# Attention weights of the last two units turned through DRAM, sends moved to ScalarE, first mean after the last score step

**Profiler page.** How to read it: one execution, slowest core, us unless ns; L and a number is a source line. 1 busy time by engine, 2 the same in 40 slices (tenths; PEclk the granted TensorE clock), 3 DMA queues, 4 the chain that set the end, 5 groups by cost and what they waited for, 6 DMA issues and landing times.

```text
span 1188.4 us, 17185 instructions
## 1 busy us (share of the span) xinstructions
PE 1172.8 (99%) x5576; PEld 958.5 (81%) x5576; DVE 691.3 (58%) x1046; ACT 449.6 (38%) x801; POOL 821.4 (69%) x597
## 2 busy tenths in 40 slices
PE   8999999999999999999999999999999999999997
PEld 5887788788878887788888878887888798868886
DVE  6777327733762376687658652565257434749843
ACT  6436423551464146200253463246315632550011
POOL 4787378628862985679749863985498548857781
PEclk9999999999999999999999999999999999999998
DMA  6346734653374337564244383538253815485622
GB/s 235 106 116 183 218 107 116 214 169 124 97 242 140 124 108 258 199 250 158 80 162 133 93 281 99 157 118 255 90 161 115 266 63 159 141 256 221 227 75 71
DMA packets 81933, 189.70 MB, mean 160 GB/s; under 512 B 10080, under 2 KB 34400, under 8 KB 81504
## 3 DMA queue, kind: packets, MB, share of 16 engines
q1 hardware_dynamic: 59088, 144.74, 37.8%
q10 hardware_dynamic: 22800, 44.39, 12.1%
HBM read 134.57 MB, written 37.75 MB: 145 GB/s over the span
## 4 chain that ended last, share of the span: by engine, by line
PE 84%; DVE 4%; ACT 3%; DMA 3%; issue 3%; ACTq 1%; POOL 1%; DVEq 0%; SPq 0%; POOLq 0%
PE proj L1264 47%; PE proj L1373 10%; PE score L1507 4%; PE turn L1507 4%; PE mbank L1437 2%; PE obank L1437 2%; PE obank L1507 2%; PE mbank L1507 2%; DMA big<-big 2%; DVE six L1113 2%; PE proj L1282 1%; PE score L1431 1%; PE score L1430 1%; ACT six L829 1%; ACT six L822 1%
## 5 line engine op out<-in xcount | busy, mean ns | idle before, releaser
L530 POOL TENSOR_TENSOR wl<-raw_w,wh 128x512 fp32r<-128x512 f32 x350 | 496.5, 1439 | 35.5 <-POOL wh L521 31.7
L521 POOL TENSOR_SCALAR wh<-raw_w 128x1024 fp32r<-128x1024 f32 x176 | 215.7, 1226 | 276.1 <-PE proj L1373 98.2
L1264 PE MATMUL proj<-hh,wh 128*128 128x512 f32 x1016 | 401.5, 395 | 0.5 <-DVE big L1199 0.5
L1264 PE MATMUL proj<-hh,wl 128*128 128x512 f32 x1016 | 395.9, 390 | 0.0
L1264 PE MATMUL proj<-hl,wh 128*128 128x512 f32 x1016 | 395.5, 389 | 0.0
L1264 PEld LDWEIGHTS proj<-hh,wh 128*128 128x128 f32 x1016 | 190.8, 188 | 42.6 <-issue 3.2
L1264 PEld LDWEIGHTS proj<-hl,wh 128*128 128x128 f32 x1016 | 190.9, 188 | 40.9 <-issue 1.9
L1264 PEld LDWEIGHTS proj<-hh,wl 128*128 128x128 f32 x1016 | 190.7, 188 | 40.3
L644 ACT ACTIVATE six<-big 128x512 f32<-128x512 f32 x23 | 14.4, 627 | 195.9 <-DVE big L1199 192.4
L1034 DVE TENSOR_TENSOR group<-big,group 128x512 f32<-128x512 f32 x24 | 37.5, 1613 | 72.2 <-ACT big L742 71.9
L829 ACT ACTIVATE six<-six,rs 128x512 f32<-128x512 f32 x96 | 68.0, 716 | 29.9 <-DVE rs L1106 28.9
(11 more groups left out here) (253 smaller groups left out, 1909.7 us busy)
## 6 DMA issues: line engine op xcount, KB each, us to landing
raw_w<-weights SPq DMA_DIRECT2D x174, 512.0 KB, 3.8
big<-turn_scratch SPq DMA_DIRECT2D x160, 128.0 KB, 3.4
gate_scratch<-gstage ACTq DMA_DIRECT2D x48, 256.0 KB, 4.9
turn_scratch<-pair_spare SPq DMA_DIRECT2D x24, 512.0 KB, 3.3
six<-gate_scratch ACTq DMA_DIRECT2D x16, 768.0 KB, 4.7
big<-big ACTq DMA_DIRECT2D x64, 128.0 KB, 3.6
yh<-yh ACTq DMA_DIRECT2D x64, 128.0 KB, 2.4
turn_scratch<-w SPq DMA_DIRECT2D x16, 512.0 KB, 5.1
```

The lines of the kernel that those rows point to most:

```text
L521: pool.tensor_scalar(wh[:, slot, :, :], src, 1.0, 1.0, ALU.mult, ALU.mult).then_inc(pool_high.sem, 1)
L530: ins = pool.tensor_tensor(wl[:, slot, half, :], src[:, half, :], wh[:, slot, half, :].bitcast(F32), ALU.subtract)
L1264: last = pe.matmul(dst, a[:, slot, k, :], b[:, k, :], start=(k == 0 and a is wh and b is hh), stop=(k == KT - 1 and a is wl))
```

**Old kernel.**

| | before |
|---|---|
| time of the runs, median | 1189.3 us |
| profiled execution: time, span | 1190.19 us, 1188.4 us |
| TensorE busy | 1172.8 us (99%) |
| VectorE busy | 691.3 us (58%) |
| ScalarE busy | 449.6 us (38%) |
| GpSimd busy | 821.4 us (69%) |
| DMA | 189.70 MB, mean 160 GB/s |
| granted TensorE clock, mean | 0.997 |

**Reference program.**

```python
h = rms_norm(x, norm_g)
proj = einsum('bsd,dc->bsc', h, w_in)           # q, k, v, gates of A, B, C and the merge gates
o_a = gla(fwd) + flip(gla(bwd))                 # A: gated linear attention, 4 heads
y_a = rms_norm(o_a, gla_norm_g) * silu(a_g)
w = softmax(q1 k1) - lam * softmax(q2 k2)       # B: differential attention, 4 heads
y_b = rms_norm(w @ v_b, diff_norm_g) * (1 - lam_init) * silu(b_g)
y_c = merged_dilated_windows(q_c, k_c, v_c) * silu(c_g)   # C: 8 heads, masked softmax
z = einsum('bsgw,gwd->bsgd', stack(y_a, y_b, y_c), w_branch)
x = x + sum(sigmoid(merge) * z, axis=2) @ w_out
```

**Change tried.** All twelve units are turned on VectorE and go through DRAM, as six pairs. ScalarE issues all six sends; SyncE keeps the loads and the returns. The transposes on TensorE and the copies on VectorE are gone. The first `mean_of` stands behind `scores(7)`; the last values wait for the third step of ScalarE's chain (the logarithm that reads `mbank`) in place of the finished inverse roots. The returns 0, 1, 2 follow the loads 13, 14, 15 as before.

```diff
-BY_DRAM = 10
-BY_PE = list(range(BY_DRAM, UNITS))
-PAIRS = BY_DRAM // 2
+PAIRS = UNITS // 2
...
-            def send(G, m):
-
-                sp.wait_ge(*turned_32.at(G, 2 * m + 2))
-                sp.dma_start(turned_d[m, :, :], pair_buffer(m)[:, :, :].rearrange("p n s -> p (n s)")).then_inc(sent[m].sem, 16)
...
-                        if j == 13:
-                            send(L * NG + i, 0)
-                            bring(L * NG + i, 0)
-                        if j == 14:
-                            send(L * NG + i, 1)
-                            send(L * NG + i, 2)
-                            bring(L * NG + i, 1)
-                        if j == 15:
-                            send(L * NG + i, 3)
-                            bring(L * NG + i, 2)
-                    send(L * NG + i, 4)
+                        if j >= 13 and j < 16:
+                            bring(L * NG + i, j - 13)
                     bring(L * NG + i, 3)
                     bring(L * NG + i, 4)
+                    bring(L * NG + i, 5)
...
+                    def send(m):
+
+                        act.wait_ge(*turned_32.at(G, 2 * m + 2))
+                        act.dma_start(turned_d[m, :, :], pair_buffer(m)[:, :, :].rearrange("p n s -> p (n s)")).then_inc(sent[m].sem, 16)
+
                     def exp(j):
                         act.wait_ge(*max_ready.at(G, j + 1))
                         if j >= 4:
                             act.wait_ge(*turned_32.at(G, unit_of(j - 4) + 1))
+                            if j in (6, 10, 13, 15):
+                                send((6, 10, 13, 15).index(j))
...
                     scale(10)
+                    send(4)
                     scale(11)
+                    send(5)
...
-                        if u < BY_DRAM:
-                            turn_32(u)
-                            turn_32(u + 1)
+                        turn_32(u)
+                        turn_32(u + 1)
...
                     inverse(10)
+                    turn_32(10)
                     inverse(11)
+                    turn_32(11)
...
-                    turned(10)
-                    turned(11)
...
+                    scores(7)
                     mean_of(mbank, 1)
-                    scores(7)
                     fill(8)
                     pe.wait_ge(*y_read.at(G, 1))
                     pe.wait_ge(*back_b.at(G, 2 * 64))
                     values((in_eighths(obank[:, :]), slice(P, 2 * P), [keys_of(wt, k) for k in range(QB)]))
-                    fill(3)
-                    turn_weights(10)
-                    turn_weights(11)
-                    fill(4)
+                    fill(7)
...
-                    pe.wait_ge(*r_done.at(G, 1))
-                    pe.wait_ge(*back_c.at(G, (PAIRS - 2) * 64))
-                    pe.wait_ge(*wt_ready.at(G, len(BY_PE)))
+                    pe.wait_ge(*act_grp.at(G, 3))
+                    pe.wait_ge(*back_c.at(G, 4 * 64))
```

More of the change, by code:

```diff
@@ L267, in build @@
         out_done = sig("out_done", 5)
-        turn_done = sig("turn_done", len(BY_PE))
         act_free = sig("act_free", len(BY_ACT) * NG, 2)
@@ L313, in build @@
         rs_ready = sig("rs_ready", UNITS)
-        turned_32 = sig("turned_32", BY_DRAM)
-        wt_ready = sig("wt_ready", len(BY_PE))
+        turned_32 = sig("turned_32", UNITS)
         y_read = sig("y_read", 3, 1)
@@ L342, in build @@
         back_b = sig("back_b", 2 * 64)
-        back_c = sig("back_c", (PAIRS - 2) * 64)
+        back_c = sig("back_c", 4 * 64)
         swapped = sig("swapped", 2 * 64)
@@ L404, in keys_of @@
             return t.rearrange("p k s -> p (k s)").rearrange("p (a k e) -> p a k e", a=8, k=QB)[:, :, k, :]
-        def one_of_pair(t, u):
-            m, n = u % 4 // 2, u % 2
-            return t.rearrange("p k s -> p (k s)").rearrange("p (m a k j n) -> p m n k a j", m=2, a=4, k=QB, n=2)[:, m, n, :, :, :]
         def in_eighths(t):
@@ L1131, in group @@
                         turn_32(u)
-                    def turned(u):
-                        dve.wait_ge(*turn_done.at(G, BY_PE.index(u) + 1))
-                        dve.tensor_copy(one_of_pair(wt, u), turn[u % 2][:, :].rearrange("p (k a j) -> p k a j", k=QB, a=4)).then_inc(wt_ready.sem, 1)
                     for u in range(4, 10, 2):
@@ L1438, in values @@
                         last.then_inc(out_done.sem, 1)
[L1440 to L1447, removed]
                     def mean_of(dst, n):
```

**Outcome.** Change in run time: +3.3%.

The changed kernel takes 1229.52 us (median of four runs, 1225.77 to 1230.76) against 1189.46 us before (now the median of four): 1.0327 times as long, 95% interval 1.0313 to 1.034. It is slower by 40 us. The profiled execution is the fastest of the four; its span is 1224.0 us, 35.6 us more than before.

A forecast was written before the change was run, and what follows sets the result against it. TensorE, busy 99% and without a gap in the changed stretch, was taken as the bound. Removing 7.0 us of transposes and up to 1.7 us of waiting gave 1180.6; some 3 us of stalls made it 1183.5 us, between 1179.8 and 1192.

The forecast's parts named there:

- what is removed: TensorE's path, eight groups: transposes gone, 7.0 us, and most of the first mean's 1.7 us wait; together up to 8.7 us.
- when the sixth send goes: Second group, ScalarE: scale 11 ended at 236.45; with two turns and two issues more the send goes at about 238.7.
- the sizes of the trip: Before the last values: send lands in 3.3 to 4.5 us, issues 1.7, return 3.4; stalls none to about 1 us a group.
- its other side: Near-full DMA engines delay the sixth return to 250.2; each group stalls 2 us, time 1196.6 us; slower had chance 0.14.
- one chain: Sixth pair's send, landing, four issues and return, in series: all back between 247.1 and 248.3, TensorE wanting them at about 248.2.
- that ScalarE's queue only helps: Sends on ScalarE's queue pass SyncE's waiting loads, which helps; no size was given.
- the early sends wait for nothing new: Early sends on ScalarE: they wait for nothing that the exponentials did not already wait for; no size was given.

**Why the prediction was wrong.**

**The main cause.** A sixth pair of weight tiles is brought back from DRAM at the end of SyncE's row of returns, and TensorE, which had no gap there, now waits for it ahead of the last values in all eight groups: 31.6 us in all. With each of these waits its granted clock falls to 0.50 (1.2 GHz), and the values behind it go from 3.65 us to between 5.0 and 6.6 us, 44.8 against 29.2 us over eight groups. TensorE's busy time grew by 7.5 us (15.6 us more in these values, some 8 us less for the transposes that are gone) and its idle time by 28.1 us (31.6 us of the new wait, about 3 us less in its other listed waits); together that is the 35.6 us by which the span grew. With the last two units turned on TensorE again and the rest of the change kept, the kernel took 1198.44 us, with the sixth pair 1229.52; the pair costs about 31 us net of the transposes that it saves. With the pair sent but not brought back it took 1204.71 us (1197.81 to 1215.51), so the return alone is worth some 24 us.

**Right: what is removed.** The forecast took 7.0 us of transposes and up to 1.7 us of waiting for the first mean off TensorE's path. They did go: the mean's wait fell from 1.7 to 0.5 us, and in the third group, from its first score matmul (297.21 us before, 307.13 after) to its last values (365.11, 376.49), less the 2.82 us of waiting, TensorE needs 66.5 us instead of 67.9. The saving of 1.4 us there is more than the 1.1 that was forecast for a group; what the other 0.3 us are is open. That the mean's wait fell because the mean was moved is not shown: with the same move and five pairs it was 3.6 us.

**Right, in part by luck: when the sixth send goes.** The forecast had it 10.4 us ahead of the start of the last values before the change. In the first group that is 122.7 us (the values began at 133.03), and it went at 122.83. But the forecast had added two turns and two issues to the end of the last scale, which in this group is 119.45 us in the kernel before, and that gives 121.7. It went 1.1 us later, in part because VectorE, before it turned the first unit of the sixth pair, stood idle for 1.55 us until the third send had landed, whose buffer that pair uses again. The forecast had no such wait; it came in two groups of eight. In the second group the send went 9.3 us before TensorE was ready for the values, where 9.5 was forecast.

**Wrong: the sizes of the trip.** This is the step that failed. The forecast gave the sixth send 3.3 to 4.5 us to land and the return 3.4 us, and so let TensorE wait none to 1 us a group. The 3.3 and the 3.4 are medians over the whole kernel, and the 3.3 that of the sends out of two of the three buffers; no row gives the 4.5. In the eight groups the sixth send took 5.8 to 7.6 us and the last return 4.4 to 5.8 us from its last issue, and TensorE waited 4.0 us a group on the mean. In the first group the trip from 122.83 us ended at 136.45, 13.6 us instead of 8.4 to 9.6. The trace of before had the signs of it. The fifth send was issued at 235.31 us and its return only at 242.27, 7.0 us later; over the kernel sends took up to 7.8 us and returns up to 6.8. The forecast quoted the first of these and still used the medians. With 7.0 us for the send, its own sum would have had all back at 250.8 us, 2.6 us after TensorE wants the values (an estimate from the forecast's other terms). It did name this outcome as its other side, at 2 us a group and 1196.6 us in all, and gave slower a chance of 0.14; the wait became twice that, and the clock came on top. In this stretch of the changed kernel the DMA engines are at a share of 0.8 to 1.1, and a transfer is to be priced by its neighbours there.

**Wrong: one chain, where there are two.** The forecast followed only send, landing, return. SyncE works in order, so a second chain ends just as late: third send, third return, a load, then twelve issues. When the sixth return was given data that was already there, the wait did not shrink (38.4 us, 1233.94 us in all). When the sixth send was left out and that return kept, 32.5 us were left (1224.77 us). When the send was kept and the return left out, 17.0 us (1204.71 us), of which some 13 us would be there with five pairs already (an estimate: 6.2 us with five pairs and the transposes, and the 7.0 us of the transposes). The return is the larger part.

**Wrong: that ScalarE's queue only helps.** The forecast said that the early sends wait for nothing new, which holds, but not that ScalarE is in order too. The third send stands behind the scaling and exponentials ahead of it in the program: it went at 113.77 us in the first group, where SyncE had issued it by 110.6, and the return that waits for it went from 115.83 to 120.46 us. With five pairs and ScalarE's sends the kernel took 1198.44 us, 0.67% more than before (0.34 to 1.01%), the moved mean included; with six pairs and SyncE's sends 1222.19 us, 0.6% less than the full change. The Trainium skill, "DMA: Bandwidth & Descriptors", section "Issuing engines are not separate DMA queues", says that transfers of all issuing engines run on the same DMA engines, and that another issuer saves only its own issuing time. The traces agree in that the sends landed no slower from ScalarE: with five pairs 4.3 us at the median over all sends from SyncE (before the change) and 4.1 from ScalarE; with six pairs 5.1 from SyncE and 4.4 from ScalarE. What the queue changed is when a send starts.

**Missing: the clock.** No term stood for it, since TensorE had run at 1.00 in this stretch. In the 5.6 us after the wait of the second group the granted clock is 0.70 on the mean, between 1.2 and 2.4 GHz. With 14 useless matmuls ahead of the wait, which left 2.05 us of idleness, it stayed at 1.00, the values took 3.65 us again and the kernel 1217.46 us, 12 us less. The Trainium skill, "TensorE: Matmul & The Clock Gate", Part 1, describes the same two levels and that idleness leads to the lower one; the trace agrees.

**What stays open.** Why the return is late is not separated into its four issues, its 0.5 MB and the time at which SyncE's row of returns begins. With send and return cut to a quarter, all issues kept, the wait was 20.7 us (1212.7 us), so the bytes have a part, and 20.7 us are there at a quarter of them. Why a send needs 6 to 7 us to land in this stretch is open too: leaving out 0.75 MB of gate stores behind it did not help (1229.38 us).

**What to carry to other kernels.**

Where the bottleneck engine has no gaps, a unit of work moved off it must come back ahead of the moment at which it is wanted; price the way back by the latest transfers of the same stretch, not by a median over the kernel. Follow every in-order queue that the data passes, the issuer's too: a transfer issued by a busy engine is as late as the work in front of it, and each return stands behind all earlier ones. A new wait on TensorE can cost more than its length, since the clock may fall with it; here that was 16 us on 31.6.

**What the runs showed of the hardware that was not expected.**

- A small transfer is not quick in a full stretch: with the sixth pair cut to a quarter its send of 128 KB took 5.19 us to land in the third group, against 4.3 us at the median for the sends of 512 KB in the kernel before.
- Four issues of 128 KB returns take 1.73 us in one place (at 111.25 us after the change) and 3.37 us in another (at 115.83 us before it, right behind a load and a send). Why was not tested.
- 14 matmuls whose result nobody reads, put into each wait of about 4 us, made the kernel 12 us faster.
- Moving the sends from SyncE to ScalarE left their landing time as it was (4.3 and 4.1 us at the median with five pairs); it moved their start.
